# A two-layer decoder step in f32: norm tails in chunks of tokens, and output projections in seven products

**Trace summary.** One profiled execution on the slowest core, in us unless ns is written; L12 is line 12 of the kernel. 1 busy time (PEld: TensorE's weight loads), 2 busy tenths in 40 slices (PEclk: granted clock), 3 DMA queues, 4 the chain that ended last, 5 costly groups with the idle time before them and its releaser, 6 DMA issues. The chain is left out here.

```text
span 4937.4 us, 82552 instructions
## 1 busy us (share of the span) xinstructions
PE 4283.9 (87%) x33016; PEld 3158.5 (64%) x33016; DVE 2783.5 (56%) x3905; ACT 1081.8 (22%) x1979; POOL 319.0 (6%) x443
## 2 busy tenths in 40 slices
PE   8997989877767789999996999688886969999997
PEld 5565335444434478887993655377784548888896
DVE  4798665289921355555335122479986155555444
ACT  1200554344431112222001011122222012222100
POOL 0000000400054000000000000122220000000000
PEclk9998999899978899999997999799997979999998
DMA  3012000399965211112442231422213211111343
GB/s 101 22 39 64 1 1 1 89 345 348 363 192 155 70 34 42 42 42 59 118 118 90 70 111 65 156 62 56 62 34 154 73 63 39 40 42 52 103 116 119
DMA packets 539511, 463.29 MB, mean 94 GB/s; under 512 B 77602, under 2 KB 453962, under 8 KB 534747
## 3 DMA queue, kind: packets, MB, share of 16 engines
q1 hardware_dynamic: 508386, 409.36, 26.2%
q10 hardware_dynamic: 21088, 32.80, 2.0%
q0 software_dynamic: 9728, 16.80, 1.2%
HBM read 397.01 MB, written 61.71 MB: 93 GB/s over the span
## 5 line engine op out<-in xcount | busy, mean ns | idle before, releaser
L313 PE MATMUL proj_acc<-hT,oT 128*128 128x352 f32 x864 | 258.4, 462 | 6.2 <-SPq L287 6.2
L2440 PE MATMUL fdown_acc<-hidden,oT 128*128 128x176 f32 x1584 | 248.3, 316 | 0.0
L2440 PEld LDWEIGHTS fdown_acc<-hidden,oT 128*128 128x128 f32 x1584 | 242.8, 193 | 0.7 <-issue 0.5
L313 PEld LDWEIGHTS proj_acc<-hT,oT 128*128 128x128 f32 x864 | 165.4, 192 | 99.5 <-SPq L287 7.1
L2184 PE MATMUL fup_acc_a<-h,w_up_first 128*128 128x264 f32 x704 | 169.7, 396 | 50.8 <-ACTq L2217 50.8
L2184 PEld LDWEIGHTS fup_acc_a<-h,w_up_first 128*128 128x128 f32 x704 | 137.5, 196 | 77.4 <-ACTq L2217 52.9
L517 DVE TENSOR_SCALAR_CACHE_REDUCE oT<-scores,proj_cand 128x384 bf16<-128x384 f32 (+1 forms) x186 | 164.4, 943 | 1.1
L2184 PE MATMUL fup_acc_c<-h,oT 128*128 128x264 f32 x704 | 163.8, 386 | 0.0
L2184 PE MATMUL fup_acc_d<-oT 128*128 128x264 f32 x704 | 163.8, 386 | 0.0
L2184 PE MATMUL fup_acc_b<-oT 128*128 128x264 f32 x704 | 163.8, 386 | 0.0
L2184 PE MATMUL fup_acc_d<-h,oT 128*128 128x264 f32 x704 | 163.8, 386 | 0.0
(11 more groups left out here) (645 smaller groups left out, 8608.0 us busy)
## 6 DMA issues: line engine op xcount, KB each, us to landing
oT<-in_ffn_w_down SPq DMA_DIRECT2D x96, 704.0 KB, 4.5
fup_w<-in_ffn_w_up SPq DMA_DIRECT2D x66, 512.0 KB, 4.9
scores<-in_cache_sb_k SPq DMA_DIRECT2D x128, 256.0 KB, 5.8
qb<-in_cache_sb_k SPq DMA_DIRECT2D x128, 256.0 KB, 6.2
qi<-in_cache_sb_v SPq DMA_DIRECT2D x128, 256.0 KB, 5.8
ka<-in_cache_sb_v SPq DMA_DIRECT2D x128, 256.0 KB, 6.3
w_up_first<-in_ffn_w_up SPq DMA_DIRECT2D x22, 512.0 KB, 3.8
x_between<-oT SPq DMA_DIRECT2D x16, 528.0 KB, 2.7
```

Source lines behind the costliest of these rows:

```text
L313: last = pe.matmul(acc[u][0:m, c, 0:CW], w[u][:, k, 0:m], hT[:, k, c * CW:(c + 1) * CW], start=(k == 0), stop=(k == KD - 1))
L2440: last = pe.matmul(bank[n], weights[:, k, :], moving[:, k, :], start=begin and k == 0, stop=k == DOWN_K - 1, skip_group_check=True)
```

**Old kernel.**

- median of 3 runs: 4936.85 us (4935.93, 4936.85, 4940.91)
- span of the profiled execution: 4937.4 us (no separate total is recorded for it)
- TensorE busy: 4283.9 us, 87%
- VectorE busy: 2783.5 us, 56%
- ScalarE busy: 1081.8 us, 22%
- GpSimd busy: 319.0 us, 6%
- aout, ro: 1555.0 to 1719.6 us, 3837.5 to 3996.8 us
- down-projection of layer 0 and 1: 2303.5 to 2646.7 us, 4586 to 4915 us

**Task.**

```python
        xp = xp + rms_norm(op, norm_mix_post[i])
        hp = rms_norm(xp, norm_ffn_pre[i])
        fp, cp = conv_ffn(hp, ...)
        xp = xp + rms_norm(fp, norm_ffn_post[i])
```

**Patch.**

`stage_out` is rewritten after the pattern of `stage_ffn_down`: 12 steps, chunks of tokens outermost, halves of 4 input blocks and 176 tokens, seven products of 4 matmuls each, five PSUM banks (a, b, c, cc, d). All eight weight tiles have buffers and are loaded at once; the weight mixes are made in the first chunk only and kept. The taps are turned behind step 1 and taken in step 2. x before the addition comes back by chunk, and x is saved by chunk.

In both stages the norm now goes by chunks. The squares of a chunk's eight blocks are added on VectorE (`add_squares`), one full-width matmul with ones sums them over partitions and leaves the result on all 128 (`sums`), and root, reciprocal (`invert`), scale and addition (`residual`) of chunk c - 1 are placed between the steps of chunk c. For the next norm, ScalarE squares the new x (`square_again`), VectorE folds eight blocks into one (`fold`), and one more matmul, root and reciprocal follow. In the down-projection chunk c - 1's second norm is done within chunk c's steps; in `stage_out` chunk 0's is done in chunk 2 and chunk 1's behind the last step. The zero matmuls, the spreading matmuls and the copy to `K.rstd` go. In `build`, x and h change places, as the new x is made where the product was.

The core of the diff, `stage_out` first, then `stage_ffn_up`, `stage_ffn_down` and the calls:

```diff
-def stage_out(nc, K, name, src, kt, loads, dst, x_in, x_out, gain, gain_next, fetch=None, first=None, taps=None, follow=(), save=None):
...
+def stage_out(nc, K, name, src, loads, dst, x_before_dram, gain, gain_next, first, taps, follow, save):
...
+    STEPS = [(c, q) for c in range(NCH) for q in range(KD // 2)]
...
-        w = [first if u == 0 and first is not None else s.sb(f"w{u}", [P, kt, P]) for u in range(2)]
...
+        tile = [first if n == 0 and first is not None else s.sb(f"w{n}", [P, KD, P]) for n in range(KD)]
+        mixes = s.sb("mixes", [P, KD // 2, 3, OUT_K, P])
+        t1, t2, t4 = (s.sb(n, [P, OUT_K, OUT_HALF]) for n in ("t1", "t2", "t4"))
+        p1, u2, u3 = (s.sb(n, [P, OUT_HALF]) for n in ("p1", "u2", "u3"))
+        before = s.sb("before", [P, 2, KD, CW])
+        square, total, inverse = s.sb("square", [P, 2, CW]), s.sb("total", [P, CW]), s.sb("inverse", [P, CW])
...
+            for q in range(KD // 2):
+                load(q)
+                load(q + KD // 2)
...
+            taps.load(sp)
+            for c in range(2):
+                sp.dma_start(before[:, c], x_before_dram[:, :, chunk(c)]).then_inc(fetched, 16)
...
+            def keep(c):
+                sp.wait_ge(added, KD * (c + 1))
+                sp.dma_start(save[0][:, :, chunk(c)], dst[:, :, chunk(c)]).then_inc(save[1], 16)
+
+            keep(0)
+            sp.dma_start(before[:, 0], x_before_dram[:, :, chunk(2)]).then_inc(fetched, 16)
+            sp.wait_ge(product, 7 * 8 + 5)
...
-            for bank in power:
-                pe.matmul(bank[:, :], K.zeros16[:, 0:P], K.zeros16[:, :], start=True, stop=False, skip_group_check=True)
...
-                if n >= 1:
-                    sums(0, n - 1)
-            sums(0, KD - 1)
...
+            def sums(c):
+                pe.wait_ge(totalled, 7 * (c + 1))
...
+                pe.matmul(spare[:, 0, 0:CW], K.ones[:, :], total[:, :], start=True, stop=True).then_inc(summed, 1)
...
+                pe.matmul(spare[:, 1, 0:CW], K.ones[:, :], squares(c)[:, 0, :], start=True, stop=True).then_inc(summed_again, 1)
...
+                multiply(bank["a"], quarter(q, 0, 0), tokens(c, 0, 0), True, False)
+                if c >= 1 and q == 1:
+                    sums(c - 1)
+                if c == 2 and q == 2:
+                    sums_again(0)
...
+                multiply(bank["d"], mix(q, 0), t1, True, False)
...
+                multiply(bank["b"], mix(q, 1), t2, True, True)
...
+                multiply(bank["c"], quarter(q, 1, 0), tokens(c, 0, 1), True, True)
...
+                multiply(bank["a"], quarter(q, 0, 1), tokens(c, 1, 0), False, True)
...
+                multiply(bank["cc"], quarter(q, 1, 1), t4, True, True)
...
+                pe.wait_ge(evac, 5 * m + 3)
+                multiply(bank["d"], mix(q, 2), tokens(c, 1, 1), False, True)
+                if m == 1:
+                    taps.turn(pe, K, spare)
+            sums_again(1)
+            sums(NCH - 1)
+            sums_again(NCH - 1)
...
+                    square_again(0)
...
-                if k == 4 and taps:
-                    taps.take(dve, acc[1])
...
+                if m >= 1:
+                    add_squares(m - 1)
+                fresh = q == KD // 2 - 1 and c < NCH - 1
+                if fresh:
+                    for i in range(3):
+                        mix_tokens(c + 1, i)
...
+                if c == 0 and q < KD // 2 - 1:
+                    for i in range(4):
+                        mix_weights(q + 1, i)
+                if fresh:
+                    mix_tokens(c + 1, 3)
+                if m == 2:
+                    taps.take(dve, spare)
+                    dve.wait_ge(gained, 32)
+                if c == 2 and q == 0:
+                    fold(0)
+                if c >= 1 and q == 1:
+                    invert(c - 1)
+                    residual(c - 1, (0, 1))
+                if c >= 1 and q == 2:
+                    residual(c - 1, (2, 3, 4, 5))
+                if c >= 1 and q == 3:
+                    residual(c - 1, (6, 7))
+            invert_again(0)
+            add_squares(LAST)
+            fold(1)
+            invert(NCH - 1)
+            residual(NCH - 1, tuple(range(KD)))
+            invert_again(1)
+            fold(NCH - 1)
+            invert_again(NCH - 1)
...
-            dve.wait_ge(saved, 16 * KD)
+            dve.wait_ge(saved, 16 * NCH)
...
+        p1, u2, u3 = (spare_w[:, i * DOWN_HALF:(i + 1) * DOWN_HALF] for i in range(3))
+        inverse = spare_w[:, 3 * DOWN_HALF:3 * DOWN_HALF + CW]
...
+        total = s.sb("total", [P, CW])
...
+        def x_before(c):
+            return hidden[:, 0:KD, chunk(c % 2)]
+
+        def squares(c):
+            return hidden[:, KD:2 * KD, chunk(c % 2)]
...
+            def fetch(c):
+                if c < 2:
+                    sp.wait_ge(product, 28 * (c + 1))
+                else:
+                    sp.wait_ge(added, KD)
+                sp.dma_start(x_before(c), x_saved[:, :, chunk(c)]).then_inc(fetched, 16)
...
+                if m == 4:
+                    fetch(0)
+                if m == 8:
+                    fetch(1)
                 sp.wait_ge(product, 7 * m + 1)
...
+                if m == 9:
+                    fetch(2)
...
-            for b in power:
-                pe.matmul(b[:, :], K.zeros16[:, 0:P], K.zeros16[:, :], start=True, stop=False, skip_group_check=True)
...
+            def sums(c):
...
+                pe.matmul(power[0][:, 0:CW], K.ones[:, :], total[:, :], start=True, stop=True).then_inc(summed, 1)
...
                 multiply("d", s1, t1, True)
                 if m == 0:
                     ends.turn(pe, K, spare)
-                if m >= 1:
-                    sums(m - 1)
+                if c >= 1 and q == 0:
+                    sums(c - 1)
+                if c >= 1 and q == 3 and gain_next is not None:
+                    sums_again(c - 1)
...
-            sums(LAST)
-            pe.wait_ge(first_done, LAST + 1)
-            pe.wait_ge(evac, 5 * (LAST + 1))
-            spread_rows(0)
+            sums(NCH - 1)
             if gain_next is not None:
-                for k in range(KD):
...
-                pe.wait_ge(scaled, KD)
-                spread_rows(1)
+                sums_again(NCH - 1)
...
+                if c >= 1 and q == 0:
+                    root(c - 1)
+                if c >= 1 and q == 2 and gain_next is not None:
+                    square_again(c - 1)
+                if c >= 1 and q == 3 and gain_next is not None:
+                    root_again(c - 1)
...
+            root(NCH - 1)
...
+                square_again(NCH - 1)
+                root_again(NCH - 1)
...
+            def add_squares(m):
...
+                    dve.tensor_tensor(total[:, :], total[:, :], square[:, i, :], ALU.add).then_inc(totalled, 1)
...
+            def invert(c):
+                dve.wait_ge(rooted, c + 1)
+                dve.reciprocal(inverse, inverse).then_inc(inverted, 1)
...
+                    at = dst[:, k, chunk(c)]
+                    dve.scalar_tensor_tensor(out=at, in0=at, scalar=gcol[:, k:k + 1], in1=inverse, op0=ALU.mult, op1=ALU.mult)\
+                       .then_inc(scaled, 1)
...
+                dve.tensor_tensor(at, at, x_before(c)[:, k, :], ALU.add).then_inc(added, 1)
...
+                    low = squares(c)[:, 0:width, :]
+                    dve.tensor_tensor(low, low, squares(c)[:, width:2 * width, :], ALU.add).then_inc(folded, 1)
...
+                dve.reciprocal(K.rstd[:, chunk(c)], K.rstd[:, chunk(c)]).then_inc(inverted_again, 1)
...
                 mix_weights(m, 3)
+                if c >= 1 and q == 1:
+                    residual(c - 1, (2, 3, 4))
+                if c >= 1 and q == 3 and gain_next is not None:
+                    invert_again(c - 1)
...
+                if c >= 1 and q == 0:
+                    invert(c - 1)
+                    residual(c - 1, (0, 1))
+                if c >= 1 and q == 1:
+                    residual(c - 1, (5, 6, 7))
+                if c >= 1 and q == 2 and gain_next is not None:
+                    fold(c - 1)
...
                 if m < LAST:
-                    for i in range(3):
-                        mix_weights(m + 1, i)
+                    mix_weights(m + 1, 0)
+                add_squares(m)
+                if m < LAST:
+                    mix_weights(m + 1, 1)
+                    mix_weights(m + 1, 2)
...
+            invert(NCH - 1)
+            residual(NCH - 1, tuple(range(KD)))
             if gain_next is not None:
-                dve.wait_ge(rooted, 2)
-                dve.reciprocal(inverse[1][0:96, :], inverse[1][0:96, :]).then_inc(inverted, 1)
+                fold(NCH - 1)
+                invert_again(NCH - 1)
...
+            stage_out(nc, K, "ro", h, column_loads(I.rk_w_o[0], KD), x, S.x, I.norm_mix_post[1], I.norm_ffn_pre[1], F.w_up, F.prepare(),
+                      F.follow(), F.keep_x)
...
```

(6 more changed lines are left out.)

431 lines of the change are left out of this document (268 added, 163 removed).

**After the run.** The kernel now needs 1.5% less time.

The kernel after takes 4861.78 us (median of 4 runs, 4857.28 to 4865.11) against 4937.19 for the kernel before (4935.93 to 4940.91): a ratio of 0.985, 95% interval 0.9836 to 0.9863. The forecast was 4862. The profiled execution spans 4861.7 us, against 4937.4.

What follows compares the result with a forecast made beforehand. TensorE's queue inside the products and the chain behind the last product bound the kernel. Down-projections 53.8 plus output projections 22.1 save 75.9 us: 4937.4 becomes 4861.5, said as 4862; range 4845 to 4889.

Steps and rivals of the forecast that it cites:

- fourth rival: Down-projections: the sums' time comes back as a wait for the last weight quarter, 28 us lost, 4890; chance 0.05.
- first rival: Output projections: handovers to VectorE eat the gain, 1 us more per step, 24 us, 4883; chance 0.2.
- the third: Rival: output projections' products run at the low clock, five PSUM banks in turn with small waits; 5062; chance 0.03.
- second rival: More gain: down-projections' weight wait shrinks or tails' sums stay at high clock; 8 to 14 us, 4851; chance 0.14.
- the signs: Down-projection steps about 23.5 us, tail about 22; output projections' products 115 to 117, first steps over 10, later 8.6, tails near 33.
- in-loop sums, a step: Down-projections, between second and third product: two sums cost 1.3 to 1.4 us in each of 11 steps, 14.9 removed.
- new sum in the loop, each: Full-width sum per chunk on TensorE in the down-projections: 0.75 us with waits; four in layer 0, two in layer 1.
- products of the down-projections: Zero matmuls 0.8 us and old sums 14.9 removed, new sums 3.0 or 1.5 added: 12.7 and 14.2 less.
- waits in its steps: Output projections' products: 0.2 us a step for waits, taking 100.1 to 102.5.
- its slow start, layer 0 and 1: Output projections' start, waiting for weight tiles and mixes: 3.0 us above ideal in layer 0, 4.8 in layer 1.
- taps in the loop, with what follows: Turning the taps in the output projections' TensorE loop: 44 small transposes in 4.9 us and four more, 5.4.
- Cover: 0.5 us: Down-projections: second weight mix ready at 2.8 us, third product wants it at 3.3; cost 0, up to 0.5 a step.

Runs made afterwards that it cites:

- two_additions_out: Kernel after with two more VectorE additions of 352 columns at the end of each output-projection step; 4862.31 us, ratio 0.9843.
- sums_twice: Kernel before, each in-loop sum of the down-projections run again into a spare bank, extras always on columns 0 to 31; 4942.08 us.
- sums_same_group: Kernel before, each in-loop sum of the down-projections run twice, the second on the same 32 columns; 4955.73 us, ratio 1.0036.
- six_additions: Kernel after with six more VectorE additions of 340 columns between the down-projections' first and second weight mix; 4921.42 us, ratio 0.996.
- sums_other_group: Kernel before, each in-loop sum of the down-projections run twice, the second on the next 32 columns; 4936.49 us, ratio 0.9994.
- sums_split: Kernel before with the two in-loop sums of a down-projection step on two column groups, norms wrong; 4924.25 us, ratio 0.997.
- taps_in_tail: Kernel after with the taps turned behind the output projections' last product, in three free banks; 4849.23 us, ratio 0.982.

**Why the prediction was right, and where its terms were off.**

**What held.** TensorE's queue inside the products and the chain behind them set the stages. The sums were in series: taking them out gave the whole of their time, and no wait came in their place. Against the fourth rival stand the waits at the second product: 1.3 and 2.1 us in the two layers before, 1.8 and 1.3 after. One of them, at 2472.69, is 1.21, over the 1 us that I had named as a limit, and it is alone. The full-width sum was no loss for want of column groups: there are four of them in the loop, at 0.59 us. The first rival fell by the trace (settled steps of 8.36 us) and by two_additions_out; the third by the clock of 0.95 and 0.94. The second rival's reasons didn't come either: the waits for weights are 3.4 us before and 3.1 after, and the tail's last sum takes 1.54 us, at a clock of 0.61 over the tail. Of the signs, the down-projection's steps (23.5 us in the mean), the tails and the first steps came as forecast; settled steps of the output projections are shorter than 8.6 us, and chunk 1's fold on VectorE begins 5.6 us behind the last product and not at it.

**Terms, forecast and measured:**

| term | forecast | measured |
|---|---|---|
| in-loop sums, a step | 1.35 | 1.40 in the step shown, 1.36 in the mean |
| new sum in the loop, each | 0.75 | 0.59 |
| third to fourth product | none | 0.11 less a step |
| products of the down-projections | 12.7 and 14.2 less | 14.2 and 16.1 less |
| tail of the down-projection, layer 0 | 21.8 | 22.2 |
| tail of layer 1 shortened by | 13.3 | 13.4 |
| products of the output projection, layer 0 | 115.0 | 114.5 |
| waits in its steps | 0.2 each | 0 |
| its step boundaries and changes of chunk | 2 | 1.5 |
| its slow start, layer 0 and 1 | 3.0 and 4.8 | 3.3 and 6.9 |
| taps in the loop, with what follows | 5.4 | 7.6 |
| its tail | 32.8 | 33.2 |
| the four stages | 75.9 | 80.7 |
| untouched code | 0 | -5.0 |

The products of the down-projections gained 3.4 us more than forecast: 0.16 for each of six new sums and 22 x 0.11 between the third and fourth product (3.39 became 3.28). In the output projections mis-sized terms cancel: the 0.2 a step for waits (2.4) isn't there, but the taps cost 7.6 in the first stage (5.9 and 1.7 in the products behind them, a step of 10.1 us instead of 8.4), and the second stage starts 2.1 us more slowly than I had it. I had priced the taps' instructions and not the granted clock behind them. So the hit to 0.3 us is in part luck: a stage sum that was 4.8 short met 5.0 lost in code that nobody touched. The parts are what the prediction got right, within 2.4 us each.

"Cover: 0.5 us" was low. It is 0.84 us in 10 of 22 steps and 1.43 to 1.47 in 12, which is why three added additions (1.6 us) cost 10 us by the stages: with 0.5 everywhere they would have cost 24.

Left open: what moves the code that no kernel here touches. The first down-projection's first matmul, behind the same code, stands at 2303.5 us in the profile of the kernel before, 2301.6 in that of sums_twice and 2297.8 in that of sums_same_group. The kernels are the same up to there. Totals of single profiles are not good to better than this, and whether the new output projection has a part in the 5 us is as open (see the stretches above).

**What to carry to other kernels.**

Ask of each small instruction on the bounding engine whether it stands in series there, and test it by doubling it; but put the double exactly where the original is, or it may run for nothing beside it. Before replacing a small matmul, look whether two of them can stand on different column groups: that alone was worth 15 us here, in a kernel with mixed-up sums; what a right one would pay for keeping them apart is open. And work added to a covered engine costs nothing until the cover is gone, then its own time, and then, in six_additions, the clock as well. So price the cover step by step, as it differs between steps, and look at the granted clock behind each new wait.

**What the runs showed of the hardware.**

- Two float32 matmuls with 32 output columns each, on different groups of the array's columns and different banks (sums_other_group), start within 0.01 us of each other; on the same group they follow at 0.30 us an instruction. sums_split shows it for two groups of the same bank (a gap of 0.71 us for four instructions, against 1.30 on one group). The Trainium skill, page "TensorE: Matmul & The Clock Gate", section "Measured speedup vs the span model", gives 2.38 times for three column groups with 512 columns moving; these runs agree that groups run at once, and show two in the time of one (gaps of 1.31 and 1.30 us). Three do so too, in the row sums of the kernel before: six instructions of 352 columns take 0.79 us, as long as two on one group.
- A wait of 1.97 to 2.21 us inside an otherwise full stretch of products went with a lower granted clock in the product behind it in nine of eleven cases (5.23 instead of 3.55 us, six_additions), and of eleven waits of 1.58 to 1.62 us none did. The two long ones without it were of 2.21 us.
- The granted clock also fell at 44 small transposes, though TensorE was busy through them: in the first layer they took 4.34 us, behind a wait of 1.11, with the clock at 0.50 from 1585.2 us on, and the product behind took 2.71 us instead of 1.36. In the second layer, with no wait in front, they took 2.89 us at full clock, and it was 0.50 from 3831.1 to 3834.4 us, with products of 1.77 and 2.55. Without them in the loop (taps_in_tail) the clock stays at 1.00, and in the tail they delay nothing.
- Five banks in turn with a product every 1.19 us held a clock of 0.95 and 0.94 over all products, and 1.00 behind the slow start and the taps (1592 to 1676 and 3834.5 to 3917 us). The Trainium skill, page "TensorE: Matmul & The Clock Gate", warns in the section "A second HAM failure mode: psum-queue depth-cycling", of a clock that goes up and down when banks are cycled; no run here shows that.
